# A hybrid decoder layer: projection weights packed into two ring slots, weight sums formed earlier, and VectorE forming the lower parts of the plain token quadrants

## What was changed

The eight `pp` units become two ring items `ple`, each a full slot with four tiles (256 rows by 512 columns), multiplied by a new function `project`; S2, S4, A12 and S3 of block 1 move to other slots, and block 1 begins S1, A11, S2, S4, A12, S3. VectorE forms the first S1 sum before the norm's factor, S1's lower part and the S2 sum after the first mix, S2's lower part and the S4 sum after the second, and the lower parts of B11, B22 and B21, which were GpSimd's. The leading product (`lead_out`) moves to the end of VectorE's list. ScalarE's list changes with it.

```diff
-    pp = [square("pp", j, "w_ple_proj", "p", PD // P) for j in range(DC)]
+    pp = [("pp", j, []) for j in range(DC)]
...
-        if f == f0:
-            out += [("A11", f), ("S1", f), ("A12", f), ("S2", f), ("S4", f), ("S3", f)]
-            if f > LEAD:
-                out[0:2] = [("S1", f), ("A11", f)]
+        if f == LEAD:
+            out += [("S1", f), ("A11", f), ("S2", f), ("S4", f), ("A12", f), ("S3", f)]
+        elif f == f0:
+            out += [("S1", f), ("A11", f), ("A12", f), ("S2", f), ("S4", f), ("S3", f)]
...
+        if _f0 == LEAD:
+            ITEMS += [("ple", 0), ("ple", 1)]
+            LOADS += [("ple", 0), ("ple", 1)]
...
             lead_up(0)
             quadrant_hi("B11")
-            for j in range(4):
-                projected(j)
-                round_freed(pp0 + j)
-                if j == 1:
-                    quadrant_hi("T1")
+            projected(0)
+            projected(1)
+            quadrant_hi("T1")
+            projected(2)
+            projected(3)
+            round_freed(ITEM[("ple", 0)])
+            projected(4)
             quadrant_hi("B21")
-            projected(4)
-            round_weights(ITEM[("A11", LEAD)])
             projected(5)
             quadrant_hi("T2")
-            round_weights(ITEM[("S1", LEAD)])
             projected(6)
-            round_weights(ITEM[("A12", LEAD)])
+            quadrant_hi("B22")
             projected(7)
-            quadrant_hi("B22")
             quadrant_hi("T3")
-            round_weights(ITEM[("S2", LEAD)])
             quadrant_hi("T4")
-            round_freed(pp0 + 6)
-            round_freed(pp0 + 7)
+            round_freed(ITEM[("ple", 1)])
             lead_upper(0)
...
-                if j >= 1:
-                    add_square(0, j - 1)
-                    gained_lo(0, j - 1, R_FFN)
-            add_square(0, DC - 1)
-            gained_lo(0, DC - 1, R_FFN)
-            token_factor(1)
+                add_square(0, j)
+                gained_lo(0, j, R_FFN)
...
+            weight_sum("S1", LEAD)
+            token_factor(1)
             lead_scale(0)
             for c in range(HC):
                 ins = normed(c)
             ins.then_inc(hn_ok, 1)
             dve.wait_ge(hn_ok, 1)
             mixed(1, "B12", "B11")
+            sum_lower("S1", LEAD)
             for c in range(HC, DC):
                 ins = normed(c)
             ins.then_inc(hn_ok, 1)
             dve.wait_ge(hn_ok, 2)
             mixed(2, "B22", "T1")
-            lead_out(0)
+            sum_lower("S2", LEAD)
+            quadrant_lo("T1")
+            quadrant_lo("B11")
             mixed(3, "B22", "B12")
             mixed(4, "B21", "T2")
-            quadrant_lo("T1")
-            sums_freed(pp0 + 4)
             quadrant_lo("T2")
-            sums_freed(pp0 + 5)
+            quadrant_lo("B22")
+            sum_lower("S4", LEAD)
+            quadrant_lo("B21")
             quadrant_lo("T3")
-            sums_freed(pp0 + 6)
             quadrant_lo("T4")
-            sums_freed(pp0 + 7)
+            lead_out(0)
...
-            def quadrant_lower(b, uses):
-                pool.wait_ge(bq_hi_ok, hi_count(b))
-                pool.wait_ge(tq_ok, uses)
-                g_.tensor_tensor(bq_lo[b][:], raw_quad(b), bq_hi[b][:].bitcast(F32), ALU.subtract).then_inc(bq_lo_pool, 1)
...
+            def project(j):
+
+                t, k = NTH[("pp", j, 0)], ITEM[("ple", j // PACK)]
+                pe.wait_ge(tile_read[t % 2], t // 2)
...
+                if j % PACK == 0:
+                    lo_ready(pe, k)
...
-                    if b[0] == "B":
-                        pe.wait_ge(bq_lo_pool, 1 + ("B11", "B21", "B22").index(b))
-                    else:
-                        pe.wait_ge(bq_lo_dve, int(b[1]))
+                    pe.wait_ge(bq_lo_dve, 1 + ("T1", "B11", "T2", "B22", "B21", "T3", "T4").index(b))
...
-            for n in range(U["gate"] + 1, U["pp"] + DC):
-                run(n)
+            run(U["gate"] + 1)
+            for j in range(DC):
+                project(j)
```

More of the change, by code:

```diff
@@ L105 @@
 UNITS = [(t, k, u) for t, (_, _, us) in enumerate(TILES) for k, u in enumerate(us)]
+PACK = UC // (PD // P)
 FIRST = {}
@@ L142 @@
 LOAD = {_l: _k for _k, _l in enumerate(LOADS)}
-SPAN = [2 if _i[0] == "unit" else 1 for _i in ITEMS]
+SPAN = [2 if _i[0] in ("unit", "ple") else 1 for _i in ITEMS]
 HALF, IN_HALF = [], []
@@ L404, in hybrid_decoder_step @@
         hn_ok, tq_ok, bq_hi_ok = sem("hn_ok"), sem("tq_ok"), sem("bq_hi_ok")
-        bq_lo_pool, bq_lo_dve = sem("bq_lo_pool"), sem("bq_lo_dve")
+        bq_lo_dve = sem("bq_lo_dve")
         s_sum, s3_sum, s_lo = sem("s_sum"), sem("s3_sum"), sem("s_lo")
         v1_ok, p5_ok, u2_ok, silu_ok = sem("v1_ok"), sem("p5_ok"), sem("u2_ok"), sem("silu_ok")
+        pp_done = sem("pp_done")
         lead_sc, lead_si, lead_sq, lead_hm = sem("lead_sc"), sem("lead_si"), sem("lead_sq"), sem("lead_hm")
@@ L472, in hybrid_decoder_step @@
         raw_slot = dict(B11=1, T1=3, B21=5, T2=7, B22=9, B12=11, T3=11)
-        hi_order = (("B11", "T1", "B21", "T2", "B22", "T3", "T4") if LEAD == 1
-                    else ("B11", "T1", "B21", "B22", "T2", "T3", "T4"))
+        hi_order = ("B11", "T1", "B21", "T2", "B22", "T3", "T4")
         def raw_quad(b):
@@ L502, in got_tile, with got_projected, packed @@
             eng.wait_ge(w_used, ITEM[("unit", LAST_UNIT[t])] + 1)
+        def got_projected(eng, j):
+            if j % PACK == PACK - 1:
+                eng.wait_ge(w_used, ITEM[("ple", j // PACK)] + 1)
+            else:
+                eng.wait_ge(pp_done, (PACK - 1) * (j // PACK) + j % PACK + 1)
+        def packed(ap):
+            return ap.rearrange("p (c v) n -> p c (v n)", c=PD // P)
         def got_product(eng, kind, f):
@@ L537, in x_is_new @@
                 eng.wait_ge(xn_ok, c + 1)
-        U = {k: FIRST[(k, 0)] for k in ("iq", "ik", "q", "k", "v", "xr", "ga", "gb", "wo", "gate", "pp", "pg")}
+        U = {k: FIRST[(k, 0)] for k in ("iq", "ik", "q", "k", "v", "xr", "ga", "gb", "wo", "gate", "pg")}
         start_order = (TT, 0, 1, 2, 3)
@@ L562, in load @@
                     _, _, (w, r0, rc, c0, cc, _, _) = UNITS[f]
+                elif kind == "ple":
+                    w, r0, rc, c0, cc = "w_ple_proj", 0, PD // P, P * PACK * f, P * PACK
                 else:
@@ L565, in load @@
                 if k >= RING:
[L566 to L569, removed]
+                    before, f = LOADS[k - RING]
+                    if before in ("unit", "ple"):
+                        lo_ready(sp, ITEM[(before, f)])
+                    elif before == "gate":
                         lo_ready(sp, ITEM[("A12", f)])
@@ L575, in load @@
                 src = a[w][0, P * r0:P * (r0 + rc), c0:c0 + cc].rearrange("(c p) n -> p c n", p=P)
-                sp.dma_start(wraw[:, k % RING, 0:rc, 0:cc], src).then_inc(w_loaded[k % RING], 16)
+                dst = packed(wraw[:, k % RING]) if kind == "ple" else wraw[:, k % RING, 0:rc, 0:cc]
+                sp.dma_start(dst, src).then_inc(w_loaded[k % RING], 16)
             def pages(dst, pool, b, got):
@@ L748, in round_weights @@
                     dst, src = operand_of(whi, k)[:, 0:rc, 0:cc], wraw[:, load % RING, 0:rc, 0:cc]
+                elif kind == "ple":
+                    load = LOAD[(kind, f)]
+                    act.wait_ge(w_loaded[load % RING], 16 * (load // RING + 1))
+                    dst, src = operand_of(whi, k), wraw[:, load % RING]
                 elif kind in ON_DVE:
@@ L1162, in projected @@
                 t = NTH[("pp", j, 0)]
-                got_tile(act, t)
+                got_projected(act, j)
                 read_tile(sc.copy(two(pp[:, j, :]), acc(t)), t)
@@ L1194, in lead_upper @@
                 sc.copy(f_up[:, f, :], hmul[f % 2][:]).then_inc(f_hi, 1)
-            pp0 = ITEM[("unit", U["pp"])]
             token_root(1)
@@ L2046, in lower_weights @@
                         parts = 4
+                elif kind == "ple":
+                    rc, cc = UC, P
+                    hi, lo = operand_of(whi, k), operand_of(wlo, k)
+                    raw = wraw[:, LOAD[(kind, f)] % RING]
                 else:
@@ L2237, in wait_operand @@
                     pe.wait_ge(m_lo, c + 1)
-                elif n == U["pp"]:
-                    job_read(pe, ("p", TT - 1))
-                    job_read(pe, ("p", TT))
                 elif n in [FIRST[("down", 0, q)] for q in range(len(FFN_PARTS))]:
@@ L2276, in run @@
                     ins.then_inc(w_used, 1)
+            def project(j):
+                t, k = NTH[("pp", j, 0)], ITEM[("ple", j // PACK)]
+                pe.wait_ge(tile_read[t % 2], t // 2)
+                if j == 0:
+                    job_read(pe, ("p", TT - 1))
+                    job_read(pe, ("p", TT))
+                if j % PACK == 0:
+                    lo_ready(pe, k)
+                cols = slice(P * (j % PACK), P * (j % PACK + 1))
```

(9 more changed lines are left out.)

## The program it belongs to

```python
def _layer(x, p_l, conv_buf, h0, attend, lw):
    h = _rmsnorm(x, norm_mix)
    z = h @ w_in
    ...
    x = x + (jax.nn.sigmoid(ga) * branch_a + jax.nn.sigmoid(gb) * branch_b) @ w_o
    h2 = _rmsnorm(x, norm_ffn)
    x = x + (jax.nn.silu(h2 @ w_ffn_gate) * (h2 @ w_ffn_up)) @ w_ffn_down
    h3 = _rmsnorm(x, norm_ple)
    x = x + jax.nn.sigmoid(h3 @ w_ple_gate) * (p_l @ w_ple_proj)
    return x, (k, v, ik, h_last, new_buf)
```

## Baseline

| | before |
|---|---|
| time, median of 3 (lowest, highest) | 1018.2 us (1017.28, 1019.97) |
| the profiled execution | 1019.38 us, span 1017.7 us |
| busy: TensorE, VectorE, ScalarE, GpSimd | 981.4, 601.5, 490.7, 495.9 us |
| chain that ended last | TensorE 87%, VectorE 6%, DMA 2%, ScalarE 2% |
| TensorE busy, 580 to 587 us | 6.79 us, granted clock 1.00 |
| 587 to 592.5 us | 0.00 us |
| 592.5 to 600 us | 7.24 us, granted clock 0.63 |
| 600 to 604 us | 0.00 us |
| 604 to 611 us | 6.93 us, granted clock 0.76 |
| 611 to 640 us | 29.00 us, granted clock 1.00 |

### Its profile

The page is one execution under the profiler, slowest core; times in us unless marked ns, Lnnn a source line. Parts: engine busy times, 40 slices in busy tenths (PEclk is TensorE's granted clock), DMA queues, the critical chain, the costliest instruction groups (busy, mean ns, idle before and its releaser), DMA issues.

```text
span 1017.7 us, 19363 instructions
## 1 busy us (share of the span) xinstructions
PE 981.4 (96%) x7593; PEld 934.5 (92%) x7593; DVE 601.5 (59%) x972; ACT 490.7 (48%) x905; POOL 495.9 (49%) x359
## 2 busy tenths in 40 slices
PE   6999999899999999999999969999999999999997
PEld 4986899789999998989999959999999999999997
DVE  5126899588996454423366887731577414754586
ACT  5334233588995434433333655531455413554455
POOL 2423452156887454434353286663466634654440
PEclk9999999999999999999999979999999999999999
DMA  6633356543222342232361223342233431333302
GB/s 191 196 51 88 105 162 186 177 125 83 74 79 63 105 104 68 59 88 74 90 199 40 74 74 97 104 129 80 63 105 104 125 104 42 105 88 113 112 1 88
DMA packets 168635, 102.13 MB, mean 100 GB/s; under 512 B 12498, under 2 KB 160626, under 8 KB 168290
## 3 DMA queue, kind: packets, MB, share of 16 engines
q1 hardware_dynamic: 168546, 100.91, 35.1%
HBM read 93.26 MB, written 7.63 MB: 99 GB/s over the span
## 4 chain that ended last, share of the span: by engine, by line
PE 87%; DVE 6%; DMA 2%; ACT 2%; issue 1%; SPq 1%; POOL 0%; DVEq 0%; ACTq 0%; POOLq 0%
PE psD L2271 55%; PE psD L2314 21%; PE psX L2212 2%; PE psX L2508 1%; PE psX L2577 1%; PE held L2601 1%; PE held L2212 1%; PE psX L2395 1%; PE psD L2697 1%; DMA x<-x_saved 1%; DVE T_lo L1785 1%; DVE rawq L1775 1%; DMA wraw<-in_w_in 0%; DVE xn L1366 0%; DVE rawq L1780 0%
## 5 line engine op out<-in xcount | busy, mean ns | idle before, releaser
L2055 POOL TENSOR_TENSOR wlo<-wraw,whi 128x256 fp32r<-128x256 f32 (+3 forms) x229 | 373.8, 1644 | 400.3 <-ACT whi L758 399.9
L2271 PE MATMUL psD<-h_hi,whi 128*128 128x272 f32 (+1 forms) x1168 | 251.1, 296 | 0.6 <-POOL wlo L2055 0.5
L2271 PE MATMUL psD<-h_hi,wlo 128*128 128x272 f32 (+1 forms) x1168 | 243.0, 290 | 0.0
L2271 PE MATMUL psD<-h_lo,whi 128*128 128x272 f32 (+1 forms) x1168 | 242.4, 289 | 0.0
L758 ACT CAST whi<-wraw 128x1024 fp32r<-128x1024 f32 (+3 forms) x178 | 148.5, 835 | 112.4 <-PE psD L2271 88.0
L2271 PEld LDWEIGHTS psD<-h_hi,whi 128*128 128x128 f32 (+1 forms) x1168 | 184.7, 189 | 12.5 <-issue 9.5
L2271 PEld LDWEIGHTS psD<-h_lo,whi 128*128 128x128 f32 (+1 forms) x1168 | 184.3, 189 | 0.0
L2271 PEld LDWEIGHTS psD<-h_hi,wlo 128*128 128x128 f32 (+1 forms) x1168 | 183.7, 190 | 0.0
L2314 PE MATMUL psD<-T_hi,whi 128*128 128x272 f32 x336 | 98.5, 293 | 4.4 <-issue 4.3
L2314 PE MATMUL psD<-T_hi,wlo 128*128 128x272 f32 x336 | 98.0, 292 | 0.0
L2314 PE MATMUL psD<-T_lo,whi 128*128 128x272 f32 x336 | 97.6, 290 | 0.0
(11 more groups left out here) (333 smaller groups left out, 1799.6 us busy)
## 6 DMA issues: line engine op xcount, KB each, us to landing
wraw<-in_w_in SPq DMA_DIRECT2D x48, 512.0 KB, 4.4
wraw<-in_w_ffn_gate SPq DMA_DIRECT2D x22, 512.0 KB, 3.9
wraw<-in_w_ffn_up SPq DMA_DIRECT2D x22, 512.0 KB, 3.9
wraw<-in_w_ffn_down SPq DMA_DIRECT2D x16, 512.0 KB, 3.7
kpg<-in_cache_k SPq DMA_DIRECT2D x16, 256.0 KB, 3.0
wraw<-in_w_rnn_out SPq DMA_DIRECT2D x8, 512.0 KB, 4.6
wraw<-in_w_o SPq DMA_DIRECT2D x8, 512.0 KB, 6.4
wraw<-in_w_ple_gate SPq DMA_DIRECT2D x8, 512.0 KB, 3.7
```

Source lines behind the costliest of these rows:

```text
L2055: ins = g_.tensor_tensor(lo[:, r0:r1, 0:cc], raw[:, r0:r1, 0:cc], hi[:, r0:r1, 0:cc].bitcast(F32), ALU.subtract)
L2271: ins = te.matmul(psD[0:cc, b0 + half, 0:HT], w[:, c, 0:cc], m[:, k0 + c, HT * half:HT * (half + 1)], start=(part == 0 and c == 0 and w is ...
```

## Measured

Slower: a run takes 0.79% more time than it did.

| | before | after |
|---|---|---|
| time, median of 8 runs (lowest, highest) | 1018.21 us (1017.27, 1019.97) | 1026.72 us (1022.8, 1027.88) |
| ratio to before, 95% interval | | 1.0079 [1.0065, 1.0094] |
| the profiled execution | 1019.38 us, span 1017.7 us | 1025.52 us, span 1023.8 us |
| TensorE waits in the changed stage (540 to 660 us) | 0.23, 5.75 and 4.29 us | 1.18, 6.86 and 7.84 us |

A forecast was written before the change was run, and what follows sets the result against it. The prediction took TensorE to bound the kernel, except at the turn from projection to feed-forward products. It added 3.5 + 1.5 = 5 us for 1023 us, range 1016 to 1027.5, slower (chance 0.65).

The forecast's parts named there:

- the wait would not go but move: At the turn from projection to feed-forward: TensorE's 5.75 us wait before its first product becomes about 7 us within the projection.
- The chain: Before the projection copies: VectorE's S4 sum ends near 582.6 us, then ScalarE rounds S4, B11 and copies tile 0 by 584.9.
- the second wait: TensorE's wait before the product S2, 4.29 us before the change, ending when ScalarE has copied v; forecast 5 us more.
- 3.5 us for the later copy of `v`: Ahead of S2: ScalarE reaches v near 607.5 us, where it started it at 603.59 before; counted as 3.5 us more.
- 1.5 for A12 behind it: Ahead of S2: when v is reached, product A12 is still to be done, which before was behind; 1.5 us more.
- The strongest way to the other side: ScalarE gets past S4 early, lower parts take 1.3 us, one wait and its clock loss vanish: about 1010 us; faster, chance 0.2.

## Afterwards

### Why the prediction was right

The main cause of the 8 us is the order of ScalarE's list. In the change ScalarE rounds S2 and S4 as soon as the leading up tile is copied, and the S4 sum is not there yet; the first projection tiles, finished by 579.70 us, stay in PSUM until then, the first copy starting at 585.89 us. With only these two roundings put behind the projection copies the kernel took 1019.87 us instead of 1026.72 (before the change 1018.2): 6.9 us came back, TensorE's wait of 6.86 us within the projection fell to 0.88, and the product S2 started at 601.53 us instead of 608.87.

- The prediction said that the wait would not go but move: that TensorE, with two bank pairs, would stop within the projection for about 7 us. It stopped for 6.86, from 579.70 to 586.56 us. The chain was named as it came: second mix, S2's lower part, S4 sum, S4 rounding, B11, projection copy.
- It said that the second wait, ahead of S2, would grow because ScalarE copies the product A11 (`v`) behind the leading product, now last on VectorE's list, and would start the copy near 607.5 us. It started at 608.38, and the wait was 7.84 us instead of 4.29. That the two times lie so near is in part luck: the copy of the leading up tile, where the forecast's chain begins, came 1.92 us later than in the kernel before, and the chain from there to `v` was 1.0 us shorter than forecast. Of the delay 0.8 us are a copy of S1's product and a weight rounding, which now stand ahead of `v` because S1 comes before A11; the prediction did not name them. With the leading product alone put early again the wait was 2.44 us, and the time 1023.15 us.
- It said that VectorE's list, with three lower parts more, would wait on ScalarE, its steps taking 1.3 us each without GpSimd beside them. The three took 1.28 to 1.29 us (T3, with a step of GpSimd beside it, 2.35), and with these parts alone back on GpSimd the kernel took 1026.65 us, the same. VectorE was idle for 3.73 us twice in that stretch, waiting for ScalarE.
- The size was short: 5 us forecast, 6.1 in the profiled pair, 8.0 (6.6 to 9.6) by the ratio; the range, 1016 to 1027.5 us, held the result by 0.8 us only. The forecast added 3.5 us for the later copy of `v` and 1.5 for A12 behind it; its own two times for `v`, 607.5 and 603.59, give 3.9. In the profiles S2 started 4.80 us later, and A12's 1.5 us came on top. One term was left out: the sum of squares for the norm. The packed weights are rounded in one piece (1.06 us, 0.41 for a small tile before) ahead of the square of the last `w_o` tile, and VectorE's addition after it took 2.45 us while GpSimd formed their lower part (2.38 us); before, the two additions behind that tile took 1.17 and 0.71. So TensorE waited 1.18 us for the sum instead of 0.23, and all that follows on VectorE came 1 us later. Another 1 us of the profiled pair looks like chance: it is there already where TensorE waits for the last lower part of `w_o`'s input (517.60 us after, 516.61 before), behind code that the change doesn't touch, and in the seven profiles that point lies anywhere from 514.85 to 517.60.
- The strongest way to the other side, that one wait with its clock loss would vanish and give about 1010 us, was too hopeful. With the two roundings put behind the projection copies and the leading product put early as well, the kernel took 1017.54 us: the first wait was 0.88 us, but 6.53 us remained ahead of S2, because the copy of `v` then stood behind the rounding of the next block's S1, whose sum VectorE ends at 598.36 us.

If so, the change itself accounts for some 5 us of the profiled pair, and about 3 us of the 8.0 to 8.5 between the medians stay open. The profiles show one candidate. The change lets VectorE form the square sum and lower part of each `w_o` tile before it adds the next tile to `x`. Where the second `w_o` weights come early, GpSimd runs for 4.93 us without a gap, and the first of these lower parts takes 2.88 us instead of 0.77. These are rows of VectorE in the changed kernel with the leading product put early, which has this case:

```profile
522.80 0.72 DVE L1781 TENSOR_TENSOR x<-x,psD 128x544 f32<-128x544 f32 x1 [6.66 <-DMA x<-x_saved]
526.30 2.20 DVE L1735 COPY sqacc<-sqt 128x544 f32<-128x544 f32 x1 [2.78 <-ACT sqt L1170]
528.42 2.88 DVE L1756 SCALAR_TENSOR_TENSOR h_lo<-x,prmT,h_hi 128x544 fp32r<-128x544 f32 x1
531.23 0.71 DVE L1781 TENSOR_TENSOR x<-x,psD 128x544 f32<-128x544 f32 x1
```

And the kernel before, where the lower part is as slow but both additions are already done:

```profile
524.23 1.35 DVE L1764 TENSOR_TENSOR x<-x,psD 128x544 f32<-128x544 f32 x2 [6.86 <-DMA x<-x_saved]
527.73 2.19 DVE L1718 COPY sqacc<-sqt 128x544 f32<-128x544 f32 x1 [2.15 <-ACT sqt L1148]
529.84 2.92 DVE L1739 SCALAR_TENSOR_TENSOR h_lo<-x,prmT,h_hi 128x544 fp32r<-128x544 f32 x1
```

TensorE then waits 2.13 us for the second addition in the first, and not at all in the second. Of the six profiled kernels with this loop (the changed one and five variants of it) three have this wait (2.12 to 2.16 us) and three, the changed kernel itself among them, don't. The three without it were 0.8 to 1.9 us shorter than the medians of their kernels; of the three with it two were within 0.3 us of theirs, but one was 2.5 us shorter. How often it comes in the timed runs can't be seen, and the loop alone was not put back, so this is not shown.

### What to carry to other kernels

An engine's list is worked off in order, so a step that waits for a result of another engine holds everything behind it (here ScalarE waited 4.82 us for one sum, with two finished tiles to copy behind it): when a buffer comes free earlier and a step may be done sooner, ask what stands behind it, and whether its input is there sooner too. A copy that frees a PSUM bank for TensorE belongs ahead of any step that can wait. Moving work from a slow engine to a faster one changed nothing here while the faster one was itself waiting; read from the timeline's idle times, not from the busy shares, whether it is.

### What the runs showed of the hardware

VectorE's and GpSimd's steps lengthen each other when VectorE's step has both inputs in SBUF. A 128x1088 subtraction took VectorE 1.28 us alone and up to 3.57 us beside GpSimd, a 128x512 sum of two SBUF tiles 0.70 us alone and up to 2.96 beside it. GpSimd took 2.51 us for the same subtraction when VectorE was idle for part of it and up to 3.52 when it was busy. A step of VectorE with one input in PSUM kept its time: the lower part of a weight sum (`wlo<-psX,whi`) took 0.68 us at 597.18 us in the kernel before, within 6.04 us of GpSimd's work. So work taken off VectorE came back nearly whole: with the two orders mended, 3.7 us of it given to GpSimd brought the product S2 only 0.8 us nearer to the leading up tile. The Trainium skill, "GPSIMD Engine Reference", section "Key points", says that GpSimd shares its SBUF interfaces with VectorE and that instructions with two SBUF inputs contend; the rows above agree.

After a long wait TensorE runs at a granted clock of 0.50, the 1.2 GHz level, for a while that differs from run to run: products at that clock were spaced 0.23 us instead of 0.125. After each of the ten waits of 4.29 to 9.45 us in the seven profiles it was there, and also after one of 2.44 us. What it cost does not go by the length of the wait: 2.6 us of working time behind the wait of 9.45 us (two roundings moved), 2.9 behind that of 5.33 us (both orders mended, lower parts on GpSimd). So a shorter wait need not give more than its own length.
